# Reciprocal of the retention's roots ahead of the next weight split, and a new order of the first two units' products

**Trace summary.** One profiled execution on the slowest core, in us unless ns is written; L12 is line 12 of the kernel. 1 busy time (PEld: TensorE's weight loads), 2 busy tenths in 40 slices (PEclk: granted clock), 3 DMA queues, 4 the chain that ended last, 5 costly groups with the idle time before them and its releaser, 6 DMA issues.

```text
span 1371.3 us, 25320 instructions
## 1 busy us (share of the span) xinstructions
PE 1349.7 (98%) x9782; PEld 1305.4 (95%) x9782; DVE 1126.9 (82%) x1527; ACT 754.4 (55%) x837; POOL 3.4 (0%) x10
## 2 busy tenths in 40 slices
PE   8999999999999999999999999989999999999997
PEld 8998999999999999999899999989999999999996
DVE  5999988887676655699999798758888889789796
ACT  6634445564554444553444557436666666667664
POOL 0000000000000000000000000000000000000000
PEclk9999999999999999999999999989999999999998
DMA  6666544555565555466644455636888888888870
GB/s 256 200 188 188 163 140 148 173 167 190 154 200 185 184 181 184 142 197 189 199 140 148 144 185 169 211 160 249 345 316 316 334 323 327 320 337 329 336 278 31
DMA packets 57106, 295.67 MB, mean 216 GB/s; under 512 B 6336, under 2 KB 6464, under 8 KB 44608
## 3 DMA queue, kind: packets, MB, share of 16 engines
q1 hardware_dynamic: 57024, 294.51, 62.2%
HBM read 293.44 MB, written 1.05 MB: 215 GB/s over the span
## 4 chain that ended last, share of the span: by engine, by line
PE 95%; DVE 2%; ACT 1%; DMA 0%; issue 0%; SPq 0%; DVEq 0%; ACTq 0%
PE pa L1152 14%; PE pa L1156 14%; PE pa L1153 14%; PE pa L1475 9%; PE pa L1281 6%; PE pa L1457 6%; PE pa L1458 6%; PE pa L1461 6%; PE pb L1156 2%; PE pb L1152 2%; PE pb L1153 2%; PE pb L1431 1%; PE pb L1432 1%; PE pb L1304 1%; PE pb L1291 1%; PE pb L1503 1%
## 5 line engine op out<-in xcount | busy, mean ns | idle before, releaser
L390 ACT CAST whi<-raw 128x1024 fp32r<-128x1024 f32 x290 | 302.6, 1047 | 309.1 <-PE pa L1156 223.8
L669 DVE TENSOR_TENSOR wlo<-raw,whi 128x1024 fp32r<-128x1024 f32 x290 | 354.7, 1224 | 101.1 <-ACT whi L390 98.3
L973 DVE TENSOR_TENSOR blo<-braw,bhi 128x3072 fp32r<-128x3072 f32 (+1 forms) x98 | 301.3, 3093 | 38.4 <-ACT bhi L591 38.1
L591 ACT CAST bhi<-braw 128x3072 fp32r<-128x3072 f32 (+1 forms) x98 | 251.0, 2563 | 33.2 <-PE pa L1461 33.2
L681 DVE SCALAR_TENSOR_TENSOR cv<-up,con,cv 128x256 f32<-128x256 f32 x480 | 201.2, 482 | 0.0
L1152 PE MATMUL pa<-hnh,whi 128*128 128x256 f32 x768 | 189.9, 285 | 0.0
L1153 PE MATMUL pa<-hnl,whi 128*128 128x256 f32 x768 | 188.3, 283 | 0.0
L1457 PE MATMUL pa<-bhi,xgh 128*128 128x384 f32 (+1 forms) x512 | 163.6, 329 | 2.2 <-DVE xgl L1072 2.2
L1458 PE MATMUL pa<-bhi,xgl 128*128 128x384 f32 (+1 forms) x512 | 160.9, 324 | 0.0
L1153 PEld LDWEIGHTS pa<-hnl,whi 128*128 128x128 f32 x768 | 147.3, 192 | 0.0
L1152 PEld LDWEIGHTS pa<-hnh,whi 128*128 128x128 f32 x768 | 147.3, 192 | 0.0
(11 more groups left out here) (234 smaller groups left out, 2386.2 us busy)
## 6 DMA issues: line engine op xcount, KB each, us to landing
raw<-wts SPq DMA_DIRECT2D x290, 512.0 KB, 3.6
braw<-big SPq DMA_DIRECT2D x72, 1536.0 KB, 7.5
braw<-last_group SPq DMA_DIRECT2D x24, 1024.0 KB, 4.9
con<-consts SPq DMA_DIRECT2D x1, 1752.0 KB, 11.7
x<-xt SPq DMA_DIRECT2D x4, 256.0 KB, 5.8
out<-yout SPq DMA_DIRECT2D x4, 256.0 KB, 2.3
con<-consts SPq DMA_DIRECT2D x1, 137.5 KB, 2.2
```

The source lines that it names most:

```text
L390: nc.scalar.copy(whi[:, u % RING, :], raw[:, u % RING, :]).then_inc(hi_done, 1)
L591: nc.scalar.copy(bhi[:, j % BSPLIT, 0:w], braw[:, j % BRAW, 0:w]).then_inc(hi_done, 1)
L669: nc.vector.tensor_tensor(wlo[:, u % RING, :], raw[:, u % RING, :], whi[:, u % RING, :].bitcast(F32), ALU.subtract).then_inc(lo_done, 1)
L973: nc.vector.tensor_tensor(blo[:, j % BSPLIT, 0:w], braw[:, j % BRAW, 0:w], bhi[:, j % BSPLIT, 0:w].bitcast(F32), ALU.subtract).then_inc(lo ...
```

**Old kernel.**

- time, median of 3 runs: 1373.26 us (1371.94 to 1373.52)
- the profiled execution: 1373.14 us, span 1371.3 us
- TensorE matmul (PE) busy: 1349.7 us, 98%
- VectorE (DVE) busy: 1126.9 us, 82%
- ScalarE (ACT) busy: 754.4 us, 55%
- mean granted TensorE clock: 0.991
- HBM traffic: 215 GB/s over the span

**Reference program.**

```python
def mixer(x, norm_g, w_in, ...):
    hn = rmsnorm(x, norm_g)
    proj = hn @ w_in
    q, k, v, g_ret_out, glu_val, glu_gate, gate_logits = jnp.split(proj, SPLITS, axis=-1)
    ...
    r = retention(q, k, v)                       # (1, 256, 4 heads, 512)
    r = r * lax.rsqrt(jnp.mean(r * r, axis=-1, keepdims=True) + EPS)
    r = silu(g_ret_out) * r.reshape(b, s, RET_V_WIDTH)
    branch_ret = r @ w_ret_o
    ...                                          # conv branch: glu, 31 taps, layernorm, silu, w_conv_o
    gates = sigmoid(gate_logits + b_gate)
    merged = g_a * branch_ret + g_b * branch_conv
    return merged @ w_out

for i in range(2):
    x = x + mixer(x, ...)
    hn = rmsnorm(x, ffn_norm[i])
    x = x + (swiglu(hn, ...) if i == 0 else moe(hn, ...))   # moe: top 2 of 8 experts
return rmsnorm(x, final_norm)
```

**Patch.** In each layer VectorE's reciprocal of the retention's roots moves from behind the split of unit MG0 + 9 (step 5) to the end of step 4, ahead of that split. At the start of layer 0, `late` goes from 8 to 4: TensorE waits for the first cast and runs chunks 0 to 3 of the first unit, waits for the second cast and runs chunks 0 to 3 of the second, then chunks 4 to 7 of both in turn. The passes with `wlo` stay as they are.

```diff
--- before.py
+++ after.py
@@ -844,15 +844,15 @@
                     split_lo(U + MG0 + j + 4)
                     if j == 1:
                         gate_r(3)
-                    if j == 5:
-                        dve.wait_ge(rrms_done, l + 1)
-                        nc.vector.reciprocal(small[:, 16:24], small[:, 8:16]).then_inc(rinv_done, 1)
                     if j in (6, 8, 10, 12):
                         ret_norm((j - 6) // 2)
                     if j in (7, 9, 11, 13):
                         ret_lo((j - 7) // 2)
                     conv_ops(l, done, done + MG_TAPS[j])
                     done += MG_TAPS[j]
+                    if j == 4:
+                        dve.wait_ge(rrms_done, l + 1)
+                        nc.vector.reciprocal(small[:, 16:24], small[:, 8:16]).then_inc(rinv_done, 1)
 
                 def halves(src, done):
 
@@ -1252,7 +1252,7 @@
                 if l == 0:
                     pe.wait_ge(warm_zero, 1)
                     keep_warm(WARM_START, pa[1])
-                two(U, ((pa[0], 0), (pa[0], T)), oh, ol, opened(n), late=8 if l == 0 else 1)
+                two(U, ((pa[0], 0), (pa[0], T)), oh, ol, opened(n), late=4 if l == 0 else 1)
                 for j in range(2, N_GLU):
                     if j == 3:
                         stat(n, pb[0])
```

**Estimate beforehand.** The prediction took TensorE (98% busy) to bound the kernel. Retention waits of 3.1 us plus 1.4 us at the start gave 4.5 us, so 1373.26 - 4.5 = 1368.8 us, range 1367.2 to 1370.9 us.

**Effect.** New time over old: 0.9971, so close to no change.

The kernel with the change takes 1368.96 us (median of 8 runs, 1366.85 to 1369.68), the kernel before beside it 1372.6 us (median of 8, 1371.35 to 1373.52): ratio 0.9971, 95% interval 0.9961 to 0.9982, so some 4.0 us less (2.5 to 5.4). The times of the kernel before fall into two groups some 1.7 us apart (in the largest comparison: 1371.5 to 1372.2 and 1372.8 to 1373.8), so a median of few runs can move by a us on its own. The gains given in us here are worked out from the ratio and its interval, which go by all runs; the two medians alone can lie up to a us off them.

The account below looks back on a forecast made before the run.

Parts of the forecast that it names:

- the wait for the reciprocal: Ahead of the spreading matmuls in both layers: asking for the reciprocal earlier removes TensorE's waits, 1.56 + 1.57 = 3.1 us.
- nothing would give it back: Behind the retention waits: VectorE, ScalarE and the loads are paced by TensorE's finished units and move along, nothing added.
- The way to a slower kernel: Reciprocal holds VectorE, or scattered start costs some 1.7 us while VectorE takes back retention's gain: about 1374.5 us; slower 0.04.
- The start's term: Start of layer 0: 8 of 48 matmuls run before the second cast, so the third unit starts earlier; 1.4 us less.
- this middle: At the start: 1.4 us, taken between 0.9 us (clock falls again) and 2.5 us (clock stays up).
- the sum of 4.5 us: Whole kernel: 3.1 us from the two retention waits plus 1.4 us from the start.

**Why the prediction was right, and which terms were mis-sized.**

**The main cause is the wait for the reciprocal.** The prediction had it that TensorE stood still some 1.6 us per layer ahead of the matmuls that spread the retention's reciprocals, because VectorE queued a reciprocal of 0.2 us behind a weight split that needed a later cast. The runs show that this is what the change took away. With the reciprocal moved alone the kernel took 1369.54 us against 1372.01, ratio 0.9977, 3.2 us less (1.9 to 4.4), of the 4.0 us (2.5 to 5.4) of the whole change. The wait is gone from the trace in both layers. Delaying the reciprocal instead, behind two or four taps of VectorE's convolution, made the kernel slower by 3.0 and 6.6 us.

**The size of that term was a little low.** The prediction took 1.56 + 1.57 = 3.1 us from the recorded waits. Between the same two matmuls on either side the traces show 6.39 us before and 4.58 after in layer 0, 6.38 and 4.57 in layer 1: 1.81 us each, 3.6 together. The recorded wait starts at the end of the last matmul (its record is 0.28 us long, the step from one start to the next 0.12) and so leaves out that the stream was broken. That is 0.16 us of the 0.25; another 0.07 is in the spreading itself, which took 2.02 us behind the wait and 1.95 without it. The Trainium skill, TensorE: Matmul & The Clock Gate, section Step-by-step: what each phase is for, says that the drain of one matmul overlaps the fill of the next, so that only an isolated one pays for it. The 0.16 us between record and step fits that, but the ends of matmuls are modelled in these profiles; what is measured is the 1.81 us from start to start.

**That nothing would give it back was right.** The prediction had VectorE, ScalarE and the loads paced by TensorE's finished units, so that they move along. They did: the wait at the layer norm's sums is 0.6 us before and after, and the lead of 4.3 us that stands at the last matmul of layer 1's layer norm sums (833.1 to 828.8) is still 4.3 us at the last token gather of the mixture of experts (1350.5 to 1346.2).

**The way to a slower kernel did not come up.** It was feared that the reciprocal, ahead of the split, would hold VectorE until the root was there. The root is done at 232.33 us, VectorE's taps end about 233.5, and the reciprocal runs at 233.51. VectorE then waits 1.75 us for the next cast, where it had waited 1.86.

**The start's term was mis-sized: 1.4 us predicted, 0.75 in the trace.** Eight of the first 48 matmuls were moved ahead of the second cast. The prediction had them worth 0.9 us if the clock fell to half behind that cast and 2.5 us if it stayed up, did not know which, and took a value between the two. The step that failed is this middle. The 2.5 us set a new start at the full clock against an old one at half, so most of it was the clock's and not the order's. Counted from the end of the second cast, the third unit came after 7.28 us in the old order and after 6.22 and 6.32 us in the new one, all three at half clock (means of 0.55 to 0.60 over 3.8 us): the order gives 1.0 us. Of that 0.3 us was lost by chance, as the second cast ended at 11.23 instead of 10.92 us. In the old order at the full clock it took 5.79 us (16.94 - 11.15); no trace shows the new order at the full clock. With the new order alone the kernel took 1372.15 us against 1372.01 (ratio 0.9997, 0.9988 to 1.0006): the times show no gain from it, and rule out one over 1.6 us.

**That the number was met so closely is in part luck.** The two errors, +0.5 and -0.65 us, nearly cancelled, so that the sum of 4.5 us met 4.0 (2.5 to 5.4). The forecast time also started from 1373.26 us, the median of three runs, where eight runs gave 1372.6; this is why 1368.8 us lies within 0.2 us of the measured 1368.96.

**What to carry to other kernels.**

Where the bounding engine waits for a tiny result, look at what stands ahead of it in its producer's queue: here an operation of 0.2 us behind a split that TensorE did not need yet cost 1.8 us on the path, and moving it a few lines earlier was free because its own input was already there. Read the price from start to start over the gap, not from the recorded wait. Running work earlier in a wait is worth only that work's own time if the rest still depends on the late input: 8 matmuls were worth 1.0 us here. When the clock may differ between the two sides, compare both at the same clock. A gain of 1 us needs the trace, as times that fall in groups 1.7 us apart don't show it, and one pair of traces needs care too: the first two units alone end up to 1.8 us apart between executions of the same start (third unit at 16.43 to 18.20 us).

**What the hardware showed that was not expected.**

- **A wait is paid for a second time when the clock falls behind it, and its length alone does not decide that.** With the reciprocal delayed by two taps of the convolution (0.8 us) TensorE stood still 2.36 us in each layer of one execution: the 16 matmuls behind took 2.02 us in layer 0 at a clock of 1.00 (2.4 GHz) and 3.40 us in layer 1 at 0.50 (1.2 GHz). Each such fall cost 1.6 us besides the wait. The waits of 1.56 to 1.58 us were followed by the full clock in both layers of three executions, the waits of 3.15 and 3.16 us by the half clock in both layers of one. The Trainium skill, TensorE: Matmul & The Clock Gate, section What's actually happening, says that the watch on TensorE's activity runs free and is not restarted with the kernel; equal waits with unequal outcomes agree with it.
- **The same start comes with either clock.** Behind the idle time ahead of the first product the old order (both casts waited for, then all products) had a mean of 0.56 from 11.0 to 14.8 us in one profiled execution (3.37 us idle) and 1.00 in three others, of kernels with this same start (2.54, 2.54 and 2.9 us idle). In those the 40 records of matmuls on zeros ahead of the first unit had taken 6.9 to 7.5 us instead of 6.3, so the idle time was shorter. They had come up to speed later: between 4.4 and 7.3 us 16, 18 and 22 of them ran in those three, 27 in the one whose clock fell, though the granted clock is recorded as 1.00 there in all four. From the first product to the third unit it was 7.22 us against 5.73. That 1.5 us is near the distance of 1.7 us between the two groups of times, and the profiled executions fit: at half clock 1373.14 us, in the upper group of the kernel before; at the full clock 1368.30 us with the reciprocal moved alone, in the lower group of its runs. That the groups come from it is likely, but it is not shown for the runs that were not profiled.
